# Head norms moved under the projections, and a second layer whose features are turned inside the first layer's output product

### Which function is being tuned?

```python
for layer in range(2):
    h  = rms_norm(x,  norm_w[layer]) * (1.0 + scale)   + shift
    hc = rms_norm(xc, norm_w[layer]) * (1.0 + scale_c) + shift_c
    # first layer: all 5632 columns of w_in for h and hc; second: hc only for k and v
    u, v_sgu, za, q, k, v, zb = split(h @ w_in[layer])     # 1024, 1024, 1024, 1024, 256, 256, 1024
    q = rope(rms_norm(heads(q), q_norm_w[layer]))          # 8 heads of 128
    k = rope(rms_norm(heads(k), k_norm_w[layer]))          # 2 heads
    attn = softmax(q @ k_all.T / sqrt(128)) @ v_all        # k_all, v_all: context and x
    sgu = gelu(u) * (w_sgu[g] @ rms_norm(gelu(v_sgu)) + b_sgu)   # 8 groups, chunks of 128 tokens
    y = concat([sgu * silu(za), attn * silu(zb)]) @ w_out[layer]
    x = x + gate * y                                       # first layer also: xc = xc + gate_c * y_c
```

### What was edited?

Four parts, all in the first block. (1) In the first layer q is squared (ScalarE), normed and rotated (VectorE) piece by piece from the chunk's own buffers while the next chunk's product runs, is stored finished, and is loaded back when half of the last zb chunk's slots are done. The squares of v are summed one chunk later than before. (2) Keys and queries are turned ahead of the gating product, in both layers. (3) The sums of squares of the first layer's result are taken per 512 columns during its output product. The x rows are turned unnormed during the last chunk of that product, scaled in the evacuation, and multiplied by 1/rms afterwards: a row that holds 1/rms for all 256 tokens is spread over 128 partitions by a matmul of ones against the diagonals. (4) The second layer's projection begins with the chunks of v, and the context's rows are turned and made into features during the second of them.

```diff
-                g.append(Gemm(f"in{l}", W("w_in", l), D, chunks(0, 4096), t, "act_free"))
-                b1_items[1].append(("in", g[0], 0))
+                for c0, c1 in ((2, 4), (0, 2), (4, 8)):
+                    g.append(Gemm(f"in{l}", W("w_in", l), D, chunks(c0 * CH, c1 * CH), t, "act_free"))
+                    b1_items[1].append(("in", g[-1], c0))
...
-                    pool.wait_ge(sem("proj_done"), L.due("proj_done"))
-                    for j in range(2):
-                        pool.wait_ge(sem(f"q_out{j}"), 16 * 4)
+                    pool.wait_ge(sem("ring_free"), slots_done(gemms["b1_0"][-2], 1, KT // 2 // KS))
                     dma(qbs[0], q_d.rearrange("(t p) d -> p t d", p=P), "q_in")
...
-                turn_normed(x4_b1, 4, diag4)
+                if l == 0:
+                    turn_normed(x4_b1, 4, diag4)
+
+                def turn_ctx(c, s):
+                    if c != 1 or s % 2:
+                        return
+                    if s == 0:
+                        pe.wait_ge(sem("diag_ready"), E.due("diag_ready"))
+                    for t in range(TT, 4):
+                        turn([x4_b1[:, t, (2 * s + j) * P:(2 * s + j + 1) * P] for j in range(4)], "raw_ready", diag4[:, t])
+
                 for n, item in enumerate(b1_items[l]):
-                    project(item, parts=n == 0)
+                    if l and item[0] == "kv":
+                        pe.wait_ge(sem("feat_ready"), E.due("feat_ready"))
+                    project(item, parts=n == 0, each=turn_ctx if l and n == 0 else None)
                 tiles = g_out.tiles
                 pe.wait_ge(sem("sgu_in"), 16 * (2 * l + 1))
                 for g in (0, 4):
                     turn([sgu_raw[:, g + j, :] for j in range(4)])
+                pe.wait_ge(sem("qk_ready"), E.due("qk_ready"))
+                for t in range(4):
+                    turn([kvb[:, t, j * HD:(j + 1) * HD] for j in range(2)])
+                if l == 0:
+                    pe.wait_ge(sem("q_in"), 16)
+                for t in range(tiles):
+                    for h in (0, 4):
+                        turn([qb[:, t, (h + j) * HD:(h + j + 1) * HD] for j in range(4)])
...
+                def turn_raw(q):
+                    for t in range(TT):
+                        pe.wait_ge(sem("x_part"), 4 * q + t + 1)
+                        turn([x4_b1[:, t, (4 * q + j) * P:(4 * q + j + 1) * P] for j in range(4)])
+
                 if l == 0:
-                    gemm(g_out, feat_lhs(feat4), parts=True)
+                    gemm(g_out, feat_lhs(feat4), parts=True, each=lambda c, s: turn_raw(s // 2 - 1) if c == 3 and s in (2, 4, 6) else None)
+                    turn_raw(3)
+                    pe.wait_ge(sem("diag_ready"), E.due("diag_ready"))
+                    n, bank = tp_bank("tp_free")
+                    for t in range(TT):
+                        mm = pe.matmul(bank[:, t * P:(t + 1) * P], ones, diag4[:, t], start=True, stop=True)
+                    mm.then_inc(sem("tp_full"), E.up("tp_full"))
+                    tp_given["raw_ready"] += 4
...
+            def sum_parts():
+
+                g = gemms["b1_0"][-1]
+
+                def squares(c, tiles):
+                    act.wait_ge(sem("act_step"), E.cnt["act_step"])
+                    for t in tiles:
+                        act.wait_ge(sem("x_part"), 4 * c + t + 1)
+                        f(sq_junk[:, t % 2], x4_b1[:, t, c * CH:(c + 1) * CH], ACT.Square, accum_out=stat[:, 4 * t + c:4 * t + c + 1]) \
+                            .then_inc(sem("act_step"), E.up())
+
+                def behind(c, i):
+                    for two in ((0, 1), (2, 3)) if c else ():
+                        squares(c - 1, two)
+
+                stream(g, behind)
+                skip("gemm_full", g.n * g.tiles)
+                for two in ((0, 1), (2, 3)):
+                    squares(g.n - 1, two)
+                    for t in two:
+                        act.wait_ge(E.last_sem(), E.last_count())
+                        f(stat[:, 20:24], stat[:, 4 * t:4 * t + 4], ACT.Copy, accum_out=stat[:, 16 + t:17 + t]).then_inc(sem("act_step"), E.up())
+                    act.wait_ge(E.last_sem(), E.last_count())
+                    cols = slice(two[0], two[0] + 2)
+                    f(stat2[:, cols], stat[:, 16 + two[0]:18 + two[0]], ACT.Sqrt, bias=eps[:, 0:1], scale=1.0 / D) \
+                        .then_inc(sem("sd_ready"), E.up("sd_ready"))
...
-                    act.wait_ge(sem("x_ready"), E.due("x_ready"))
-                    square_sums(lambda t: x4_b1[:, t], lambda t: b1_junk[:, t], 4, 0)
-                hi_parts(4, D, feat4, by_k=True)
+                    for q in range(4):
+                        act.wait_ge(sem("raw_ready"), E.due("raw_ready"))
+                        d = feat4.at(4 * q, 4, slice(0, SEQ))
+                        f(d.hi, d.raw, ACT.Copy).then_inc(sem("hi_ready"), E.up("hi_ready"))
+                else:
+                    hi_parts(4, D, feat4, by_k=True)
...
-                        if n_q[0] >= 2:
-                            act.wait_ge(sem(f"q_out{n_q[0] % 2}"), E.due(f"q_out{n_q[0] % 2}", 16))
-                        f(prob[:, n_q[0] % 2], bank, ACT.Copy).then_inc(sem("act_free"), E.up("act_free"))
+                        q = (prob, stage)[t // 2][:, t % 2]
+                        if n_q[0] == 0:
+                            act.wait_ge(sem("za_used"), E.due("za_used", 2))
+                            act.wait_ge(sem("ms_ready"), E.seen["ms_ready"] + 1)
+                        if n_q[0] == 4:
+                            for j in range(2):
+                                act.wait_ge(sem(f"q_out{j}"), E.due(f"q_out{j}", 32))
+                        f(q, bank, ACT.Copy).then_inc(sem("act_free"), E.up("act_free"))
+                        n_q[0] += 1
+                        if t < 3:
+                            return
                         act.wait_ge(E.last_sem(), E.last_count())
-                        act.nop().then_inc(sem("q_chunk"), E.count("q_chunk"))
-                        n_q[0] += 1
+                        heads = slice(4 * (c - 6), 4 * (c - 5))
+                        by_tile = lambda v: v[:, 32:64].rearrange("p (t h) -> p t h", h=8)[:, :, heads]
+                        for u in range(4):
+                            act.wait_ge(sem("act_step"), E.cnt["act_step"])
+                            for h in range(4):
+                                hs, at = slice(h * HD, (h + 1) * HD), 32 + 8 * u + heads.start + h
+                                f(q_tmp[:, 0, hs], (prob, stage)[u // 2][:, u % 2, hs], ACT.Square, accum_out=stat[:, at:at + 1]) \
+                                    .then_inc(sem("act_step"), E.up())
+                        act.wait_ge(E.last_sem(), E.last_count())
+                        f(by_tile(stat2), by_tile(stat), ACT.Sqrt, bias=eps[:, 0:1], scale=1.0 / HD).then_inc(sem("act_step"), E.up())
+                        act.wait_ge(E.last_sem(), E.last_count())
+                        for u in range(4):
+                            act.nop().then_inc(sem("za_ready"), E.count("za_ready"))
...
-                if l == 0:
-                    act.wait_ge(sem("q_in"), E.due("q_in", 16))
-                    for t in range(tiles):
-                        for h in range(8):
-                            f(prob[:, h // 4, h % 4 * HD:(h % 4 + 1) * HD], qb[:, t, h * HD:(h + 1) * HD], ACT.Square,
-                                    accum_out=stat[:, 32 + t * 8 + h:33 + t * 8 + h]).then_inc(sem("act_step"), E.up())
-                        act.wait_ge(E.last_sem(), E.last_count())
-                    f(stat2[:, 32:64], stat[:, 32:64], ACT.Sqrt, bias=eps[:, 0:1], scale=1.0 / HD) \
-                        .then_inc(sem("sd_ready"), E.up("sd_ready"))
                 skip("unit_full", 2 * g_out.tiles)
...
+            def x_turned(q):
+
+                for t in range(TT):
+                    bank = turned()[:, :].rearrange("p (k t) -> p k t", t=P)
+                    d = feat4.at(4 * q, 4, slice(t * P, (t + 1) * P))
+                    tt(d.raw, bank, along(mod_col(1, 0, 1)[:, 4 * q:4 * q + 4], P), ALU.mult).then_inc(sem("tp_free"), E.up("tp_free"))
+
+            def x_features():
+
+                rows = turned()[:, 0:SEQ]
+                todo = [feat4.at(4 * q, 4, slice(0, SEQ)) for q in range(4)]
+                for q, d in enumerate(todo):
+                    tt(d.raw, d.raw, over(rows, 4), ALU.mult) \
+                        .then_inc(sem("tp_free" if q == 3 else "dve_step"), E.up("tp_free" if q == 3 else "dve_step"))
+                    dve.wait_ge(E.last_sem(), E.last_count())
+                    tt(d.raw, d.raw, along(mod_col(1, 0, 0)[:, 4 * q:4 * q + 4], SEQ), ALU.add).then_inc(sem("raw_ready"), E.up("raw_ready"))
+                    if q:
+                        take_rest(todo[q - 1], "feat_part")
+                take_rest(todo[3], "feat_part")
+                norm_diag(4, diag4, TT)
...
```

(128 more changed lines are left out.)

69 lines of the change are left out of this document (29 added, 40 removed).

### What did one profiled run look like?

How to read it: one execution, slowest core, us unless ns; L and a number is a source line. 1 busy time by engine, 2 the same in 40 slices (tenths; PEclk the granted TensorE clock), 3 DMA queues, 4 the chain that set the end, 5 groups by cost and what they waited for, 6 DMA issues and landing times. The chain is left out here.

```text
span 4395.3 us, 50269 instructions
## 1 busy us (share of the span) xinstructions
PE 4023.3 (92%) x20175; PEld 3134.3 (71%) x20175; DVE 2200.5 (50%) x3220; ACT 1661.2 (38%) x2270; POOL 139.8 (3%) x246
## 2 busy tenths in 40 slices
PE   5699999789799799977889999999995899999998
PEld 2466657668688688634677788888885777888887
DVE  6611123463544764375555555455547455554554
ACT  4221112341343444322224454354443445544543
POOL 2000000000000000002110000000000000000000
PEclk8799999899999999997769999999997999999999
DMA  9566555203265166532325565665561555656664
GB/s 355 184 214 206 196 183 172 92 24 120 72 192 166 64 213 196 158 115 90 117 84 169 145 186 191 187 185 188 189 219 59 183 175 144 186 190 189 186 198 162
DMA packets 351933, 719.05 MB, mean 164 GB/s; under 512 B 24478, under 2 KB 26874, under 8 KB 346858
## 3 DMA queue, kind: packets, MB, share of 16 engines
q1 hardware_dynamic: 331872, 637.74, 46.3%
q0 software_dynamic: 18192, 76.35, 5.1%
q10 hardware_dynamic: 1672, 2.24, 0.1%
HBM read 686.33 MB, written 26.48 MB: 162 GB/s over the span
## 5 line engine op out<-in xcount | busy, mean ns | idle before, releaser
L2187 DVE TENSOR_TENSOR ring_r<-ring,ring_r 128x1024 fp32r<-128x1024 f32 (+1 forms) x984 | 1189.6, 1218 | 1677.7 <-ACT ring_r L1496 1653.9
L1496 ACT ACTIVATE ring_r<-ring 128x1024 fp32r<-128x1024 f32 (+1 forms) x984 | 1029.6, 1053 | 1796.3 <-DMA ring<-in_w_in 587.2
L862 PE MATMUL acc<-ring_r,feat_hi 128*128 128x512 f32 x5120 | 1598.9, 394 | 32.3 <-DVE modc L2569 14.7
L862 PEld LDWEIGHTS acc<-ring_r,feat_hi 128*128 128x128 f32 x5120 | 956.5, 189 | 282.9 <-issue 32.1
L862 PE MATMUL acc<-ring_r,feat_lo 128*128 128x512 f32 x2560 | 1000.3, 391 | 0.0
L862 PE MATMUL acc<-ring_r,hid_t_hi 128*128 128x512 f32 x2048 | 631.5, 390 | 0.0
L862 PEld LDWEIGHTS acc<-ring_r,feat_lo 128*128 128x128 f32 x2560 | 482.7, 189 | 102.6
L862 PEld LDWEIGHTS acc<-ring_r,hid_t_hi 128*128 128x128 f32 x2048 | 383.7, 188 | 79.3
L862 PE MATMUL acc<-ring_r,hid_t_lo 128*128 128x512 f32 x1024 | 398.5, 389 | 0.0
L862 PE MATMUL acc<-ring_r,feat_e_hi 128*128 128x512 f32 (+1 forms) x1088 | 332.2, 388 | 17.1 <-DVEq L2275 9.8
L862 PEld LDWEIGHTS acc<-ring_r,feat_e_hi 128*128 128x128 f32 x1088 | 204.7, 191 | 58.3 <-issue 12.0
(11 more groups left out here) (453 smaller groups left out, 3268.4 us busy)
## 6 DMA issues: line engine op xcount, KB each, us to landing
ring<-in_ffn_up SPq DMA_DIRECT2D x256, 512.0 KB, 3.7
ring<-in_ffn_down SPq DMA_DIRECT2D x256, 512.0 KB, 3.9
ring<-in_w_mod SPq DMA_DIRECT2D x192, 512.0 KB, 5.4
ring<-in_w_in SPq DMA_DIRECT2D x176, 512.0 KB, 3.8
ring<-in_w_out SPq DMA_DIRECT2D x64, 512.0 KB, 3.7
ring<-in_even_w_in SPq DMA_DIRECT2D x64, 512.0 KB, 3.6
ring<-in_xattn_wkv SPq DMA_DIRECT2D x32, 512.0 KB, 5.4
ring<-in_even_w_out SPq DMA_DIRECT2D x32, 512.0 KB, 3.6
```

What stands on the lines that cost most here:

```text
L862: mm = pe.matmul(bank[0:l.shape[-1], 0:width], l, r, start=(kk == 0 and j == 0), stop=(kk == g.kt - 1 and j == len(terms) - 1))
L1496: f(ring_r[:, slot, 0, 0:kt, 0:width], ring[:, slot, 1, 0:kt, 0:width], ACT.Copy) \
L2187: tt(lo, raw, hi, ALU.subtract).then_inc(sem("w_lo"), E.up("w_lo"))
```

### What were the times without the change?

| | |
|---|---|
| time, median of 3 | 4401.06 us (4398.26 to 4411.34) |
| profiled execution: its time, its span | 4397.11 us, 4395.3 us |
| busy share of the span | PE 92%, PE weight load 71%, DVE 50%, ACT 38% |
| granted TensorE clock, mean | 0.943 of full speed |
| bytes over the span | 719 MB, mean 164 GB/s |
| TensorE busy, DVE busy, clock in 200 to 300 us (first layer's chunks) | 100.00, 19.38, 1.00 |
| the same in 560 to 580 us | 12.32, 15.17, 0.94 |
| the same in 840 to 860 us | 8.87, 10.88, 0.76 |
| the same in 860 to 880 us | 3.51, 16.97, 0.50 |
| the same in 1140 to 1160 us (layers' boundary) | 8.93, 8.95, 0.77 |
| the same in 1160 to 1180 us | 12.63, 12.82, 0.71 |

### Faster or slower?

Change in run time: -1.1%.

The changed kernel took 4354.25 us (median of 5, 4348.44 to 4357.36). The ratio to the kernel before is 0.9888, with a 95% interval of 0.9874 to 0.9901: 44 to 55 us less than 4403.07, the median of four executions of the kernel before. A fifth, at 14795.77 us, was disturbed and is no part of the ratio.

What follows compares the result with a forecast made beforehand. The prediction took TensorE to bound the projections and summed gains of 32 + 7 + 8 + 1 = 48 us, less 2 for new duties, to forecast 4355 us, 8 times in 10 between 4340 and 4375.

Steps and rivals of the forecast that it cites:

- 29 us at the queries: Between last projection and attention: query work moved under column chunks, first probabilities turned near 859 not 891.0, 32 us gained.
- The boundary: Between layer one's output product and layer two's projection: standstill about 17 us instead of 42, net gain 8 us.
- the turns' price: At the layers' boundary: 96 turns inside full products or ahead of the first, 1.16 us for eight, cost 14 us.
- The clock's part: At the layers' boundary: TensorE's clock and VectorE's extra steps may together take 3 us more.
- the v squares' move: At the sixth chunk: TensorE's 7.8 us wait for VectorE goes once v's squares are summed a chunk later, 7 us gained.
- nearly free on VectorE and ScalarE: In the projections: work moved under them costs almost nothing on these two engines, full price on TensorE.
- The 2 us that the prediction took off: Under the chunks: deduction of 2 us from the summed gain for VectorE's and ScalarE's new duties.
- Keys and queries turned ahead of the gating: Before layer two's attention: turning them before the gating product gains 1 to 2 us.
- The rival of the prediction: Under the chunks: late query load or VectorE's head work delays weight slots, 60 us new stalls, near 4413 us; slower: 0.03.

### Why was the prediction right, term by term?

The forecast was 4355 us between 4340 and 4375; 4354.25 was measured. Its terms were not all as good as their sum.

**The main cause: 29 us at the queries.** TensorE was the bound in the projections, and the change took work on ScalarE and VectorE out of a stretch in which TensorE stood still. From the turning of the gating weights to attention's first turned probabilities it was 54.4 us and became 25.1, which is 29.3 us of about 49 gained; the two further traces of kernels with the queries' whole part changed show 24.9 and 24.7. Before, the stretch held a chain over three engines: the load of the queries (8.7 us), 32 squares and a root (11.5), head norms and rotation (19). With the early load put alone into the kernel before, the distance was 47.7 us and the time fell by 7.0; with the load put back alone into the changed kernel, the distance was 31.1. So the load is 6 to 7 us of it. It is worth less than its 8.7 us because other work stands beside it: VectorE's gating before, the copies of the keys after. The rest is the squares, the root, the norms and, in a share that no run separates, the turning of keys and queries ahead of the gating.

The prediction put the new first turn near 859, and 32 us gained; it was 861.2, and 29.3. Its working doesn't give 859: 7 us of turning and copying and 10 to 12 of gating, from 836.6 on, end at 853.6 to 855.6. And the 10.88 us that it read as gating in 840 to 860 hold weight parts and a copy too; gating alone is 8.5 us there, and 8.4 in the changed kernel. Measured were 6.0 us until VectorE comes to its first copy, which the working left out, 8.8 of turning and copying, 8.4 of gating, and 1.9 of first maxima and exponentials, which it left out as well. That 859 came so near is in part luck.

**The boundary: mechanism right, its size too small.** The prediction had 17 us of standstill instead of 42, 14 us paid back for 96 turns moved into full stretches, 3 more for the clock and VectorE, and so 8 us net. Measured were 15.5 instead of 42.2 and 11.1 us net in the two traces; with the boundary alone put back to its old form the kernel took 4366.51 us, 12.3 more. The same stretch, from the first layer's output product to the end of the second's projection, took 489.9 to 490.8 us in the three traces with the old boundary and 477.7 to 478.8 in the three with the new one. The term that was mis-sized is the turns' price: 1.16 us for eight was read where groups of eight stand apart, each waiting for VectorE. In a full stream 16 matmuls of this turning lengthened two slots by 1.8 us, so the context's 64 matmuls (two for each of its 32 blocks) cost 7.2 us and not 9.3, and x's 32 cost some 3.6 (the output product with 24 of them took 2.7 us more) and not 4.6. The clock's part was right: five groups of three products took 1.28 us each after the gap and not 0.68, about 3 us. The second projection as a whole took 11.9 us more (285.4 instead of 273.5), of which turns and clock are 10.2 and a new wait for ScalarE is 1.0; the rest is open.

**Where it failed: the v squares' move.** The prediction said that at the sixth chunk TensorE waits 7.8 us for VectorE, held by the sums of v's squares, that "nothing waits for them" a chunk later, and counted 7 us for that. The wait did fall, to 2.34 us (1.98 and 3.50 in two other traces with the new code); but the sums for the next layer's modulation keep a wait of 2.1 to 2.5 us at this and the neighbouring chunks' ends, so only about 5.4 were there to gain. And a new holder came in: the queries' squares, table load and root, 7 us of ScalarE right at the next chunk's end, made the wait there 4.90 us where it had been 2.51, and it was 4.90 in three traces of kernels with the squares there. With those squares moved a slot later, and nothing else, it was 1.91. The slow first products, too, which the kernel before has behind its 7.78 us (1.22 us for the first pair), are not gone: they now stand behind the 4.90.

From the start of the sixth chunk to that of the first zb chunk the traces of the two kernels with the old code there (the kernel before, and the same with the early load) took 239.5 and 242.6 us, those of three with the new code 238.6, 238.6 and 236.1: 3.3 us less on average, about half of the forecast. With the squares a slot later it was 232.8. That moved work is "nearly free on VectorE and ScalarE" was true of their busy shares and false of the squares' place in ScalarE's program. The page "ScalarE: Activation LUTs" of the Trainium skill, section "What ACT_TABLE_LOAD costs", gives 1283 ns for the load itself, and the trace agrees (1.28 us, at 638.16); it adds 1380 ns of drain for each switch, of which the trace shows nothing here: the load starts 0.02 us behind the last read of the squares' sums, and the root at 639.45, 0.01 us behind the load. The 2 us that the prediction took off in all for such duties covered part of this loss.

**Keys and queries turned ahead of the gating** were given 1 to 2 us in layer two. From the projection's last product to the first probabilities it took 22.7 us before and 18.8 after: 3.9. Taken from the turning of layer two's gating weights, it is 22.2 and 22.7 us in the two traces with the old order and 18.0 to 18.6 in the four with the new one. Before, the turning and copying of keys and queries stood between VectorE's gating and attention's first products (1479.24 to 1483.85). Now it stands ahead of the gating, and attention's first products begin at 1438.91 while VectorE gates until 1440.77.

The terms come to 29.3 + 11.1 + 3.9 + 3.3 = 47.6 us, within the measured 44 to 55. The forecast's gain of 46 was right because two terms came out smaller, by about 3 and 4 us, and two larger, by about 3 each: that they cancel is luck. The rival of the prediction, new stalls under the chunks of 60 us, was right in kind and wrong in size: the worst new one under the chunks is 2.4 us longer than what stood there.

### What carries over to other kernels?

Where one engine is full in its stages, look for the stretches between them in which a chain runs over the other engines, and move its links under the stage ahead; each link alone may bring little (the load alone 7 us), all of them 29. What is moved onto the full engine is priced by how much it lengthens a full stretch, and not by its duration in a stretch that waits. And before work goes onto an engine "with room", see what it precedes in that engine's program: here 7 us on an engine that is 38% busy made the bound engine wait 2.4 us more, because the next weights' parts stood behind them.

### What did the runs show of the hardware?

The granted clock of TensorE falls in or right behind short gaps, and the price is paid afterwards. Behind the standstill of 4.90 us at the seventh chunk's end (to 643.75), the first products go by at 1.28 us for three, at a granted clock of 0.50, where the full clock gives 0.68, as TensorE's timeline of the changed kernel shows:

```profile
644.77 0.63 PE L874 MATMUL acc<-ring_r,feat_lo 128*128 128x512 f32 x1
645.20 1.05 PE L874 MATMUL acc<-ring_r,feat_hi 128*128 128x512 f32 x2
```

This lasts to about 649. Even behind 1.91 us, in the kernel with the queries' squares a slot later, the first products were slow for some 3.5 us (1.22 us for the first pair at 640.51), while behind 2.34 us in the changed kernel they were not (0.73, at a granted clock of 1.00). The length of the last gap alone doesn't tell it.

The 36 turns of keys and queries that run in one row here are matmuls against the identity (`transpose` in the kernel). TensorE's windows in the changed kernel (time, busy, granted clock, DMA share, GB/s) show the clock come back while nothing else runs on TensorE, from 842.8 to 849.4:

```profile
842.00:844.00 2.00, 1.21 (x4) 0.50 0.00 0
844.00:846.00 2.00, 2.00 (x11) 0.50 0.00 0
846.00:848.00 2.00, 2.00 (x12) 0.56 0.00 0
848.00:850.00 2.00, 2.00 (x21) 1.00 0.00 0
```

At the boundary the old kernel began its projection at full clock (0.71 us for its first pair at 1191.09) behind 128 matmuls of turning, which there are products with a diagonal, and the changed one, with four short matmuls in its gap, at half. The page "TensorE: Matmul & The Clock Gate" of the Trainium skill, section "Part 4: PE-mode transpose", says that turning in the transpose mode does not bring the full clock. Here the measurement decides for these float32 turns against the identity: the clock rose from 0.50 to 1.00 during them.
